# Delta rule's inverse: the diagonal blocks solved with even and odd columns on two sets of partitions

**Trace summary.** One profiled execution on the slowest core, in us unless ns is written; L12 is line 12 of the kernel. 1 busy time (PEld: TensorE's weight loads), 2 busy tenths in 40 slices (PEclk: granted clock), 3 DMA queues, 4 the chain that ended last, 5 costly groups with the idle time before them and its releaser, 6 DMA issues.

```text
span 3442.8 us, 41519 instructions
## 1 busy us (share of the span) xinstructions
PE 3355.2 (97%) x16098; PEld 2727.1 (79%) x16098; DVE 2270.4 (66%) x3048; ACT 1837.3 (53%) x2505; POOL 162.2 (5%) x243
## 2 busy tenths in 40 slices
PE   8999899999899999999999999999999999999998
PEld 6877688878688877888888888888778888888887
DVE  5887655895665666566666666766665666666666
ACT  4555645656545366555544554553665554454445
POOL 3032000051000000000000000000000000000000
PEclk9999999999999999999999999999999999999999
DMA  7544345544355355556556556554545655655564
GB/s 208 162 143 139 104 166 169 169 133 142 101 180 175 121 164 147 171 180 191 190 183 192 184 182 194 182 178 121 165 138 180 192 186 185 193 188 188 178 198 155
DMA packets 399891, 578.50 MB, mean 168 GB/s; under 512 B 25505, under 2 KB 222617, under 8 KB 399312
## 3 DMA queue, kind: packets, MB, share of 16 engines
q1 hardware_dynamic: 393344, 557.94, 52.5%
q0 software_dynamic: 5904, 16.75, 1.7%
q10 hardware_dynamic: 448, 1.18, 0.1%
HBM read 570.78 MB, written 4.98 MB: 167 GB/s over the span
## 4 chain that ended last, share of the span: by engine, by line
PE 85%; DVE 4%; ACT 4%; POOL 3%; DMA 2%; issue 2%; ACTq 0%; DVEq 0%
PE PS L737 82%; PE PS L734 3%; DVE WL L1924 2%; POOL ZA L2642 1%; POOL SM L2639 1%; ACT WH L1353 1%; DMA RAW<-in_w_in 1%; DVE AR L2065 0%; ACT AR L1726 0%; DMA base_scratch<-ZA 0%; DVE ZA L2118 0%; ACT SM L1729 0%; DVE SM L2332 0%; ACT AR L1733 0%; DVE AR L2330 0%
## 5 line engine op out<-in xcount | busy, mean ns | idle before, releaser
L1924 DVE TENSOR_TENSOR WL<-RAW,WH 128x1024 fp32r<-128x1024 f32 x1056 | 1295.4, 1231 | 901.3 <-ACT WH L1353 898.5
L1353 ACT ACTIVATE WH<-RAW 128x1024 fp32r<-128x1024 f32 x1056 | 1105.8, 1056 | 1004.5 <-PE PS L737 635.1
L737 PE MATMUL PS<-WH,Ah 128*128 128x512 f32 x3520 | 1419.5, 403 | 13.2 <-DVE Al L1982 6.2
L737 PE MATMUL PS<-WL,Ah 128*128 128x512 f32 x3520 | 1378.5, 392 | 0.0
L737 PE MATMUL PS<-WH,Al 128*128 128x512 f32 x3520 | 1377.2, 391 | 0.0
L737 PEld LDWEIGHTS PS<-WH,Ah 128*128 128x128 f32 x3520 | 664.7, 189 | 180.0 <-issue 28.7
L737 PEld LDWEIGHTS PS<-WL,Ah 128*128 128x128 f32 x3520 | 664.1, 189 | 142.7
L737 PEld LDWEIGHTS PS<-WH,Al 128*128 128x128 f32 x3520 | 665.4, 189 | 136.6 <-issue 6.7
L737 PE MATMUL PS<-WH,Zh 128*128 128x512 f32 x704 | 278.2, 395 | 0.6
L737 PE MATMUL PS<-WL,Zh 128*128 128x512 f32 x704 | 274.2, 390 | 0.0
L737 PE MATMUL PS<-WH,Zl 128*128 128x512 f32 x704 | 274.2, 389 | 0.0
(11 more groups left out here) (324 smaller groups left out, 2091.5 us busy)
## 6 DMA issues: line engine op xcount, KB each, us to landing
RAW<-in_w_in SPq DMA_DIRECT2D x368, 512.0 KB, 3.7
RAW<-in_w_up SPq DMA_DIRECT2D x704, 256.0 KB, 3.1
RAW<-in_w_down SPq DMA_DIRECT2D x176, 512.0 KB, 4.1
RAW<-in_w_out SPq DMA_DIRECT2D x64, 512.0 KB, 3.5
RAW<-in_w_o SPq DMA_DIRECT2D x64, 512.0 KB, 4.2
RAW<-in_w_in SPq DMA_DIRECT2D x64, 256.0 KB, 3.1
AR<-in_c POOLq DMA_DIRECT2D x2, 1600.0 KB, 7.5
AR<-bias_scratch POOLq DMA_DIRECT2D x16, 192.0 KB, 4.3
```

The lines of the kernel that those rows point to most:

```text
L737: return T.matmul(o, lhs, rhs, start=start, stop=stop, skip_group_check=True)
L1353: act(WH[:, j % NW, 0:n], raw_view(j), ACT.Copy).then_inc(*w_hi())
L1924: tt(WL[:, j % NW, 0:w], raw_view(j), WH[:, j % NW, 0:w].bitcast(F32), SUB).then_inc(*w_lo())
```

**Timings so far.**

| what | value |
|---|---|
| median of 3 runs | 3445.59 us |
| the profiled execution's own time | 3444.59 us |
| span of its trace | 3442.8 us |
| TensorE matmuls busy | 3355.2 us (97%) |
| VectorE busy | 2270.4 us (66%) |
| ScalarE busy | 1837.3 us (53%) |
| GpSimd busy | 162.2 us (5%) |
| granted TensorE clock, mean | 0.994 |
| chain that ended last | PE 85%, DVE 4%, ACT 4%, POOL 3% |

**Computes.**

```python
lower = jnp.where(strict, jnp.einsum('bnhid,bnhjd->bnhij', kb, kc) * decay, 0.0)
eye = jnp.eye(CHUNK, dtype=lower.dtype)
rhs = jnp.concatenate([vc * bc[..., None], kb * jnp.exp(gc)[..., None]], axis=-1)
sol = lax.linalg.triangular_solve(lower + eye, rhs, left_side=True, lower=True,
                                  unit_diagonal=True)
u, w = sol[..., :Dv], sol[..., Dv:]
```

**Patch.** The columns of a block are split: even ones on partitions 0 to 47, odd ones on 64 to 111. A third copy, `BROW`, holds whole rows of the block on both sets, so that each operation covers half as many elements of a partition and 112 partitions in place of 48. The load becomes four DMAs, the store two; two memsets clear the diagonal's places ahead of the steps, and another clears the unused partitions. On the three other engines the 15 places become 10. `VV` and `BASE` no longer share space.

```diff
-        i_pool = steps("base_pool", per_layer(["zero"] + [... "mul", "add" ...] + ["one"]))
+        i_pool = steps("base_pool", per_layer(["spare", "zero", "none0", "none1"] + [... "mul", "add" ...] + ["one0", "one1"]))
...
-        BASE, BTMP = ZA[0:48, 3072:4096].rearrange("p (c i) -> p c i", i=32), SM[0:48, 272:528]
+        BASE, BTMP = ZA[0:112, 3072:3584].rearrange("p (c i) -> p c i", i=32), SM[0:112, 272:400]
+        BROW = GT[0:112, 6:10, :].rearrange("p a b -> p (a b)").rearrange("p (c i) -> p c i", i=32)
...
-                for _ in range(15):          # TensorE
+                for _ in range(10):
...
-                    A.wait_ge(i_out, 16 * (l + 1))
+                    A.wait_ge(i_out, 32 * (l + 1))
...
-                for _ in range(15 + 9):      # ScalarE
+                for _ in range(10 + 9):
...
-                for _ in range(15 + 2):      # VectorE
+                for _ in range(10 + 2):
...
+                G.memset(ZA[32:64, 3072:3584], 0.0).then_inc(*i_pool(m("spare")))
                 G.wait_ge(*c_dve.at(m("lt2")))
...
-                G.dma_start(BASE, lt_scr[:, :, :]).then_inc(i_in, 16)
-                G.wait_ge(i_in, 16 * (l + 1))
+                for h in R2:
+                    G.dma_start(BASE[64 * h:64 * h + 48, :, :], lt_scr[:, h:32:2, :]).then_inc(i_in, 16)
+                    G.dma_start(BROW[64 * h:64 * h + 48, :, :], lt_scr[:, :, :]).then_inc(i_in, 16)
+                G.wait_ge(i_in, 64 * (l + 1))
+                G.wait_ge(*i_pool.at(m("zero")))
+                for h in R2:
+                    G.memset(ZA[64 * h:64 * h + 48, 3072 + h:3584:34], 0.0).then_inc(*i_pool(m(f"none{h}")))
                 for j in range(1, 31):
-                    n = 31 - j
-                    t = BTMP[:, 0:j * n].rearrange("p (c i) -> p c i", i=n)
-                    G.tensor_tensor(t, BASE[:, 0:j, j:j + 1].broadcast_to([48, j, n]), BASE[:, j:j + 1, j + 1:32].broadcast_to([48, j, n]),
+                    n, k = 31 - j, (j + 1) // 2
+                    t = BTMP[:, 0:k * n].rearrange("p (c i) -> p c i", i=n)
+                    G.tensor_tensor(t, BASE[:, 0:k, j:j + 1].broadcast_to([112, k, n]), BROW[:, j:j + 1, j + 1:32].broadcast_to([112, k, n]),
                                     MUL).then_inc(*i_pool(m(f"mul{j}")))
...
-                    G.tensor_tensor(BASE[:, 0:j, j + 1:32], BASE[:, 0:j, j + 1:32], t, ADD).then_inc(*i_pool(m(f"add{j}")))
-                G.memset(ZA[0:48, 3072:4096:33], 1.0).then_inc(*i_pool(m("one")))
-                G.dma_start(base_scr[:, :, :], BASE).then_inc(i_out, 16)
+                    G.tensor_tensor(BASE[:, 0:k, j + 1:32], BASE[:, 0:k, j + 1:32], t, ADD).then_inc(*i_pool(m(f"add{j}")))
+                for h in R2:
+                    G.memset(ZA[64 * h:64 * h + 48, 3072 + h:3584:34], 1.0).then_inc(*i_pool(m(f"one{h}")))
+                for h in R2:
+                    G.wait_ge(*i_pool.at(m(f"one{h}")))
+                    G.dma_start(base_scr[:, h:32:2, :], BASE[64 * h:64 * h + 48, :, :]).then_inc(i_out, 16)
```

More of the change, by code:

```diff
@@ L444, in program @@
         i_lt, i_in, i_out, i_ttm = sem("lt_stored"), sem("base_in"), sem("base_stored"), sem("ttm_in")
-        i_pool = steps("base_pool", per_layer(["zero"] + [f"{n}{j}" for j in range(1, 31) for n in ("mul", "add")] + ["one"]))
+        i_pool = steps("base_pool", per_layer(["spare", "zero", "none0", "none1"] + [f"{n}{j}" for j in range(1, 31) for n in ("mul", "add")] + ["one0", "one1"]))
         b_act = steps("b_act", per_layer(["id0", "id1", "id2", "id3", "sq", "vln", "vrs", "af0", "af1", "af2", "af3", "th",
@@ L2629, in base @@
                     G.dma_start(lt_scr[12 * b:12 * b + 12].rearrange("p j i -> j p i"), LT[at, :, at]).then_inc(i_lt, 16)
+                G.wait_ge(*i_pool.at(m("spare")))
                 G.memset(TTM, 0.0).then_inc(*i_pool(m("zero")))
                 G.wait_ge(i_lt, 64 * (l + 1))
-                G.dma_start(BASE, lt_scr[:, :, :]).then_inc(i_in, 16)
-                G.wait_ge(i_in, 16 * (l + 1))
-                for j in range(1, 31):
-                    n = 31 - j
-                    t = BTMP[:, 0:j * n].rearrange("p (c i) -> p c i", i=n)
-                    if j > 1:
-                        G.wait_ge(*i_pool.at(m(f"add{j - 1}")))
-                    G.tensor_tensor(t, BASE[:, 0:j, j:j + 1].broadcast_to([48, j, n]), BASE[:, j:j + 1, j + 1:32].broadcast_to([48, j, n]),
+                for h in R2:
+                    G.dma_start(BASE[64 * h:64 * h + 48, :, :], lt_scr[:, h:32:2, :]).then_inc(i_in, 16)
+                    G.dma_start(BROW[64 * h:64 * h + 48, :, :], lt_scr[:, :, :]).then_inc(i_in, 16)
@@ new lines, in base @@
+                G.wait_ge(i_in, 64 * (l + 1))
+                G.wait_ge(*i_pool.at(m("zero")))
+                for h in R2:
+                    G.memset(ZA[64 * h:64 * h + 48, 3072 + h:3584:34], 0.0).then_inc(*i_pool(m(f"none{h}")))
+                for j in range(1, 31):
+                    n, k = 31 - j, (j + 1) // 2
+                    t = BTMP[:, 0:k * n].rearrange("p (c i) -> p c i", i=n)
+                    G.wait_ge(*i_pool.at(m(f"add{j - 1}" if j > 1 else "none1")))
+                    G.tensor_tensor(t, BASE[:, 0:k, j:j + 1].broadcast_to([112, k, n]), BROW[:, j:j + 1, j + 1:32].broadcast_to([112, k, n]),
@@ L2640, in base @@
                                     MUL).then_inc(*i_pool(m(f"mul{j}")))
                     G.wait_ge(*i_pool.at(m(f"mul{j}")))
-                    G.tensor_tensor(BASE[:, 0:j, j + 1:32], BASE[:, 0:j, j + 1:32], t, ADD).then_inc(*i_pool(m(f"add{j}")))
-                G.memset(ZA[0:48, 3072:4096:33], 1.0).then_inc(*i_pool(m("one")))
-                G.wait_ge(*i_pool.at(m("one")))
-                G.dma_start(base_scr[:, :, :], BASE).then_inc(i_out, 16)
-                G.wait_ge(i_out, 16 * (l + 1))
+                    G.tensor_tensor(BASE[:, 0:k, j + 1:32], BASE[:, 0:k, j + 1:32], t, ADD).then_inc(*i_pool(m(f"add{j}")))
@@ L2647, in base @@
+                G.wait_ge(*i_pool.at(m("add30")))
+                for h in R2:
[3 more added lines that the diff above has]
+                    G.dma_start(base_scr[:, h:32:2, :], BASE[64 * h:64 * h + 48, :, :]).then_inc(i_out, 16)
+                G.wait_ge(i_out, 32 * (l + 1))
                 for b in R4:
```

**Effect.** New time over old: 1.0069, so slower.

The changed kernel takes 3466.99 us, median of 4 runs (3466.68 to 3472.86), against 3444.56 us (4 runs) for the kernel before: a ratio of 1.0069 (95% interval 1.0057 to 1.0082), 22.4 us slower.

What follows compares the result with a forecast made beforehand. TensorE was taken to bound the kernel; GpSimd ending at 282 us for TensorE's 277 grows the wait from 1.5 to 5 us, 7 us over both layers, 4 net: 3449.5 us, between 3438 and 3462.

Steps and rivals of the forecast that it cites:

- that the solve matters only through the one wait: GpSimd's solve touches TensorE only at the wait for the scattered blocks, 1.49 us in layer 0; at most about 3 us winnable.
- that the later steps may come earlier at no price: The delta rule's later steps come up to five places earlier; the waits in the attention's steps lie inside single places and stay.
- that part of the wait comes back: VectorE and ScalarE catch up during the stop, ahead of later waits such as the 4.2 us one: 4 us net of 7.
- the gain of the solve: GpSimd's pairs take 38 us, 13 less; new DMAs, memsets and store cost some 3; GpSimd ends about 10 us earlier.
- The 0.38 us for a mean operation: Estimated time of a GpSimd multiply or add at a mean of 87 elements, from rows of 30 and 108 elements.
- the price of five places: Five fewer places of twelve matmuls, 2.7 us each, bring TensorE to the wait 13.6 us earlier, at about 277 us.
- The other side: GpSimd gains 15 us, the wait goes, the 4.2 us wait is freed in both layers: 3435 us; faster by over 0.2%: 0.17.

**Why the prediction was wrong.**

The forecast was 3449.5 us in a range of 3438 to 3462; the kernel took 3466.99 us, 22.4 us over the kernel before and not 4 to 5.

**The main cause.** The loss comes from the five places that were taken away (places in the walk over the weight tiles at which TensorE, ScalarE and VectorE do other work while GpSimd solves), not from the split solve. With the split solve and the old 15 places the kernel took 3434.0 us, 11 us less than before; with 10 places it takes 3467.0 us. Of these 33.0 us, 13.2 remain when GpSimd's arithmetic is left out and nobody waits for the blocks (3434.9 us with 10 places, 3421.7 us with 15). The other 19.8 us, by subtraction, go with TensorE's longer wait for the blocks, 10.1 and 14.3 us in the two layers where it is 1.1 and 2.9 with 15 places, and with the lowered clock behind it. With the old solve and 10 places the kernel took 3482.3 us, 37 us more than with 15.

**The step that failed: that the solve matters only through the one wait.** The forecast held that GpSimd's solve touches TensorE at the wait for the blocks alone, so that at most 3 us could be won, and it put TensorE's arrival there at 277 us, by its tiles alone; it came at 270.1. With GpSimd's 30 pairs of a multiply and an add left out of the kernel before, 23.2 us were won, though the two waits were 2.8 us together. Before, TensorE lost 7.2 us on its way to the wait in layer 0 to late work of VectorE, directly and through ScalarE: VectorE was busy for 9.97 to 10.0 of every 10 us from 240 to 270 us and is slowed by GpSimd. Its taps of the convolution (multiply-adds of some 250 elements) take 472 ns without GpSimd's arithmetic, 715 ns beside the old solve and 558 ns beside the split one. The split shortened these stops to 2.8 us and, with 15 places, kept the clock from falling behind them, which gave 2.3 us more: TensorE came to the wait 62.2 us after the write that starts the solve and not 68.9, 6.7 us earlier than before. The account of layer 0, which closes by construction since all its terms are read from the same timelines, is: 1.5 us of old wait, plus 13.2 for the places, plus 6.7 for the freer VectorE, less 11.3 for the shorter round of the solve, is 10.1 us, the measured wait. The forecast had all terms but the third, and so 5 us. In layer 1 TensorE came 21.8 us earlier and the blocks 8.8, so the 1.3 us became 14.3.

The Trainium skill's page "SBUF — State Buffer", section "Who interferes with whom", says that a VectorE instruction with two SBUF inputs contends with a GpSimd instruction that reads SBUF, and calls the contention an exclusive lock. The trace agrees that they contend: the taps and the weights' low halves, with two inputs in SBUF, took 715 and 1565 ns beside the old solve and 558 and 1359 ns beside the split one, while an operation with one input in PSUM took 470 and 467 ns.

**Wrong: that the later steps may come earlier at no price.** The forecast was that later waits stay as they are. Without any wait for the blocks, the step that sums the squares of the delta rule's output came 12 us earlier with 10 places and waited 4.3 us for ScalarE, not 1.3, with its matmuls at the lower clock. Nothing was gained for it at the layer's end: from 450 to 520 us TensorE is busy for 70.0 of 70 us with either count, so no wait was left there to save.

**Wrong: that part of the wait comes back.** The forecast took the net loss as 4 us for a sum of 7, since the others could catch up during the stop ahead of later waits such as one of 4.2 us. But that one ends at 264.1 us, ahead of the wait for the blocks, where no stop at the blocks can shorten it; it was one of the stops that the solve itself caused. And the stop has a price of its own. In layer 0 TensorE's granted clock was 0.51 in the 5 us with the transposes after the stop, which took 2.82 us in place of 1.53; in layer 1 it was 0.50 while TensorE stood. Over the span its matmuls were busy 6.3 us longer.

**Near, and partly by luck: the gain of the solve.** The forecast was 38 us for the pairs, about 3 us of new load and store, and 10 us less in all. In the changed kernel the pairs took 39.8 us, and from the write that starts the solve to TensorE's first transpose of the result it was 11.3 us (layer 0) and 8.8 us (layer 1) less. But with 15 places the pairs took 40.6 and 41.5 us, and it was only 7.0 and 5.5 us less. The rest came with the lost places: in layer 0 mostly from a store and a scatter that landed sooner while TensorE stood, in layer 1 from the scatter and from pairs that ran 1.9 us faster. The forecast had none of that. The 0.38 us for a mean operation does not follow from the two rows that it names (0.23 us for 30 elements and 0.37 for 108 give 0.33 for 87); the operations that were not among the long ones took 0.41.

**Right: the price of five places.** The forecast was 13.6 us of TensorE's time. With the old solve, 10 places in place of 15 brought TensorE to the wait 13.4 us earlier, and with the split one 13.2 us (49.0 us after the write that starts the solve, not 62.2).

**The other side.** The way to faster that the forecast named, a gain of 15 us in the solve that also frees a wait of 4.2 us in both layers, was there in a smaller form: that wait fell from 4.2 to 2.8 us in layer 0 (in layer 1 it had been 2.7, and fell to 2.0), and the split gave 11 us, but only with the places kept. No count of places besides 10 and 15 was run, and the three engines' counts were not changed one by one.

**What to carry to other kernels.**

A count of places that hides one engine's work is a bet on two arrivals, and a change to the hidden work can move both: read from the new trace how long after the common start the waiting engine comes and how long the result takes, and only then change the count. Here the engine that waits was the busy one: coming five places later cost nothing that the runs show, and coming early cost the wait, the lower clock behind it, and more at a step that follows. Change the work and the spacing in separate runs; here one was worth 11 us and the other lost 33.

**What the runs showed of the hardware.**

Short operations of GpSimd held up VectorE's less than long ones, in equal number: both solves have 60 operations in a layer, of 165 elements on 48 partitions or 87 on 112 in the mean, and a tap lost about 243 ns (715 - 472) beside the long ones and 86 ns (558 - 472) beside the short ones. GpSimd was busy for nine tenths of the solve in both (46.8 of 51.3 us, 35.2 of 39.8). The number of partitions changed together with the length, so the length as the cause is likely and not shown by itself. Operations on 112 partitions cost GpSimd no more than on 48: 30 elements took 0.23 us in both. Leaving out the pairs, 46.8 us of GpSimd's time in each layer, made the whole kernel 23.2 us faster (3422.0 for 3445.2 us) with the same instructions on every other engine, though TensorE's waits for their result came to only 2.8 us. And the store and the scatter behind the solve took some 3 us less together when TensorE stood meanwhile (7.7 us for 10.7 in layer 0).
